# Four neighbouring weight rows on each partition, and activations written in chunk order

## The edit

A weight unit is the same 512 rows as before, but now partition p holds the rows 4p to 4p + 3 of the unit, one run of 16 KB in DRAM, where it held rows p, 128 + p, 256 + p and 384 + p, four runs of 4 KB. So chunk k of the tile now holds the rows 4p + k. To meet it, VectorE writes each half of a normed row, and each half of an activation row, in the same order: column 4p + k of a half goes to place 128k + p. The normed row is now written by two instructions of 512 columns instead of one of 1024, and the two instructions of `activate` write (the second one also reads one operand) with steps of 128 elements, four elements deep. ScalarE waits for eight instructions in place of four before it stores the normed rows. No instruction of TensorE changes.

```diff
@@ -283,17 +283,24 @@
 
             return ap.unsqueeze(2).to_broadcast([ap.shape[0], ap.shape[1], n])
 
+        def natural(rows):
+
+            return rows.rearrange("t (p k) -> t p k", k=KU)
+
+        def by_chunk(rows):
+
+            return rows.rearrange("t (k p) -> t p k", k=KU)
+
         weight = [a["w_gate"], a["w_gate"], a["w_up"], a["w_up"], a["w_down"], a["w_down"]]
         ring_of = [0, 4, 1, 2, 5, 3]
 
         def unit_src(at, u):
 
-            k = (u % 2) * KU
             whole = weight[u][0].rearrange("e d n -> (e d n)")
-            return whole[bass.ds(at, D * D)].rearrange("(k p n) -> p k n", p=P, n=D)[:, k:k + KU, :]
+            return whole[bass.ds(at, D * D)].rearrange("(h p kn) -> h p kn", h=2, p=P)[u % 2]
 
         def unit_tile(u):
-            return ring[ring_of[u]][:].rearrange("p (k n) -> p k n", k=KU)
+            return ring[ring_of[u]][:]
 
         def half_unit(ap, p):
 
@@ -575,7 +582,7 @@
                 s.activation(rstd[:, t:t + 1], rstd[:, t:t + 1], ACT.Sqrt).then_inc(rooted, 1)
 
             act.dma_start(sums[0:SEQ, :].rearrange("(t p) d -> p t d", p=P), hx[:]).then_inc(sums_set, 16)
-            act.wait_ge(h_rows_set, NT)
+            act.wait_ge(h_rows_set, 2 * NT)
             act.dma_start(normed_rows.rearrange("(t p) d -> p t d", p=P), normed[:, :, :]).then_inc(normed_stored, 16)
 
             act.wait_ge(top_set, 1)
@@ -661,7 +668,12 @@
                 v.tensor_scalar(rstd[0:n, t:t + 1], sq[0:n, t:t + 1], 1.0 / D, EPS, ALU.mult, ALU.add).then_inc(var_set, 1)
                 dve.wait_ge(rooted, done + 1)
                 then(v.reciprocal(rstd[0:n, t:t + 1], rstd[0:n, t:t + 1]))
-                if weight is not None:
+                if then_set is h_rows_set:
+                    for c in (slice(0, COLS), slice(COLS, D)):
+                        v.scalar_tensor_tensor(out=by_chunk(dst[:, c]), in0=natural(src[:, c]),
+                                               scalar=rstd[0:n, t:t + 1], in1=natural(weight[:, c]), op0=ALU.mult,
+                                               op1=ALU.mult).then_inc(then_set, 1)
+                elif weight is not None:
                     v.scalar_tensor_tensor(out=dst, in0=src, scalar=rstd[0:n, t:t + 1], in1=weight, op0=ALU.mult,
                                            op1=ALU.mult).then_inc(then_set, 1)
                 else:
@@ -923,12 +935,13 @@
                         def activate(h):
 
                             c = slice(h * COLS, (h + 1) * COLS)
-                            v.tensor_scalar(act_t[:, c], bank[2 + h][0:CAP, :], LIMIT + 1.0, 1.0 - LIMIT, ALU.min,
-                                            ALU.max).then_inc(up_capped, 1)
+                            v.tensor_scalar(by_chunk(act_t[:, c]), natural(bank[2 + h][0:CAP, :]), LIMIT + 1.0,
+                                            1.0 - LIMIT, ALU.min, ALU.max).then_inc(up_capped, 1)
                             dve.wait_ge(up_capped, A * 2 + (h + 1))
                             dve.wait_ge(glu_set, A * 2 + (h + 1))
-                            v.scalar_tensor_tensor(out=act_t[:, c], in0=glu_t[:, c], scalar=GLU_LIMIT,
-                                                   in1=act_t[:, c], op0=ALU.min, op1=ALU.mult).then_inc(act_set, 1)
+                            v.scalar_tensor_tensor(out=by_chunk(act_t[:, c]), in0=natural(glu_t[:, c]),
+                                                   scalar=GLU_LIMIT, in1=by_chunk(act_t[:, c]), op0=ALU.min,
+                                                   op1=ALU.mult).then_inc(act_set, 1)
 
                         def act_low_out(h):
```

## The program it belongs to

```python
def expert_block(args):
    toks, e = args
    xb = h_pad[toks]
    gate = jnp.minimum(xb @ w_gate[e] + b_gate[e], SWIGLU_LIMIT)
    up = jnp.clip(xb @ w_up[e] + b_up[e], -SWIGLU_LIMIT, SWIGLU_LIMIT)
    glu = gate * jax.nn.sigmoid(SWIGLU_ALPHA * gate)
    return ((up + 1.0) * glu) @ w_down[e] + b_down[e]
```

## Where the time went without the edit

| what | value |
|---|---|
| median time of 3 runs | 1418.68 us |
| the profiled execution: its time, and its span | 1418.45 us, 1416.7 us |
| mean granted TensorE clock, share of full speed | 0.976 |
| TensorE busy | 1362.3 us, 96% |
| VectorE busy | 1161.4 us, 82% |
| ScalarE busy | 897.7 us, 63% |
| chain that ended last: TensorE, DMA, VectorE, ScalarE | 94%, 3%, 1%, 1% |
| chain by line: the products with the high weights (L1170), with the low weights (L1176) | 50%, 25% |
| rounding of the weights on ScalarE (L567), 388 times: idle before it | 0.0 us |
| a unit of gate weights (2048 KB) from issue to landing, median | 9.3 us |

### Profiler output for the unedited kernel

One profiled execution on the slowest core, in us unless ns is written; L12 is line 12 of the kernel. 1 busy time (PEld: TensorE's weight loads), 2 busy tenths in 40 slices (PEclk: granted clock), 3 DMA queues, 4 the chain that ended last, 5 costly groups with the idle time before them and its releaser, 6 DMA issues.

```text
span 1416.7 us, 18286 instructions
## 1 busy us (share of the span) xinstructions
PE 1362.3 (96%) x6513; PEld 901.1 (64%) x6513; DVE 1161.4 (82%) x1112; ACT 897.7 (63%) x816; POOL 313.8 (22%) x201
## 2 busy tenths in 40 slices
PE   6999995999999999999999999999999999999995
PEld 5887444666666666666666666666666666666663
DVE  5766127788888888888888888888888888888885
ACT  4133104577777777777777777777777777777774
POOL 2900001122212221222122212221222122212220
PEclk9899995999999999999999999999999999999998
DMA  8002814999999999999999999999999999999984
GB/s 266 1 1 88 342 39 158 343 370 370 367 370 370 370 371 371 372 370 370 371 367 368 370 364 372 368 363 376 367 373 370 371 366 368 375 368 371 369 290 140
DMA packets 119713, 451.84 MB, mean 319 GB/s; under 512 B 6077, under 2 KB 7770, under 8 KB 119690
## 3 DMA queue, kind: packets, MB, share of 16 engines
q1 hardware_dynamic: 109738, 423.72, 79.6%
q0 software_dynamic: 6464, 21.96, 6.4%
q10 hardware_dynamic: 3488, 5.85, 1.3%
HBM read 434.41 MB, written 17.10 MB: 319 GB/s over the span
## 4 chain that ended last, share of the span: by engine, by line
PE 94%; DMA 3%; DVE 1%; ACT 1%; issue 1%; SPq 0%; ACTq 0%; POOL 0%; POOLq 0%; DVEq 0%
PE bank L1170 50%; PE bank L1176 25%; PE bank L1098 4%; PE bank L972 3%; PE bank L1157 3%; PE bank L999 3%; PE bank L992 3%; DMA ring<-in_w_in 1%; DMA wout<-in_w_out 1%; PE bank L1038 1%; PE bank L1046 0%; PE bank L1037 0%; PE bank L1047 0%; DMA sums<-y_both,to_row 0%; ACT high_of L567 0%
## 5 line engine op out<-in xcount | busy, mean ns | idle before, releaser
L789 DVE TENSOR_TENSOR ring_low<-ring,high_of 128x2048 fp32r<-128x2048 f32 x388 | 870.5, 2292 | 106.2 <-ACT high_of L567 106.2
L567 ACT ACTIVATE high_of<-ring 128x2048 fp32r<-128x2048 f32 x388 | 713.2, 1911 | 0.0
L1170 PE MATMUL bank<-high_of,x_split 128*80 128x512 f32 x2080 | 537.8, 400 | 0.0
L1170 PEld LDWEIGHTS bank<-high_of,x_split 128*80 128x80 f32 x2080 | 303.9, 149 | 161.7 <-issue 1.5
L1176 PE MATMUL bank<-ring_low,x_split 128*80 128x512 f32 x1040 | 283.3, 394 | 0.0
L455 POOL TENSOR_TENSOR pace<-steps 1x1 f32<-1x1 f32 x67 | 78.4, 1170 | 879.8 <-ACT y_both L635 569.8
L1170 PE MATMUL bank<-high_of,act_split 128*80 128x512 f32 x1024 | 262.7, 398 | 0.0
L1176 PEld LDWEIGHTS bank<-ring_low,x_split 128*80 128x80 f32 x1040 | 153.8, 148 | 87.0 <-issue 0.4
L1170 PEld LDWEIGHTS bank<-high_of,act_split 128*80 128x80 f32 x1024 | 151.4, 148 | 84.7
L635 ACT ACTIVATE y_both<-bank,gate_c 80x512 f32<-80x512 f32 x64 | 40.3, 680 | 213.1 <-PE bank L1176 213.1
L1176 PE MATMUL bank<-ring_low,act_split 128*80 128x512 f32 x512 | 139.2, 394 | 0.0
(11 more groups left out here) (187 smaller groups left out, 840.4 us busy)
## 6 DMA issues: line engine op xcount, KB each, us to landing
ring<-in_w_gate SPq DMA_DIRECT2D x66, 2048.0 KB, 9.3
ring<-in_w_up SPq DMA_DIRECT2D x64, 2048.0 KB, 9.3
ring<-in_w_down SPq DMA_DIRECT2D x64, 2048.0 KB, 8.7
ring<-in_w_in SPq DMA_DIRECT2D x2, 2048.0 KB, 16.8
wout<-in_w_out SPq DMA_DIRECT2D x2, 2048.0 KB, 13.7
hx<-in_x SPq DMA_DIRECT2D x4, 512.0 KB, 4.4
sums<-hx ACTq DMA_DIRECT2D x1, 2048.0 KB, 8.8
normed_rows<-work ACTq DMA_DIRECT2D x1, 2048.0 KB, 11.9
```

The costliest lines, as they stand in the source:

```text
L567: s.activation(half_unit(high_of[buffer], p), half_unit(ring[ring_of[u]], p), ACT.Copy).then_inc(high_set, 1)
L789: v.tensor_tensor(half_unit(ring_low[at], p), half_unit(ring[at], p), half_unit(high_of[buffer], p), ALU.subtract).then_inc(low_set, 1)
L1170: mm(bank[first_bank + h][0:CAP, :], x[:, k0 + k, :], wh[:, k, h * COLS:(h + 1) * COLS], start=False, stop=False)
```

## A guess before measuring

The prediction took TensorE to set the time in the loop over the experts. It summed 1418.7 us plus 0 to 1 us, with no gain from longer runs, to a forecast of 1418.8 us, range 1414.5 to 1428 us.

## Measured

About level: a run takes 0.49% more time than it did.

The changed kernel took 1425.22 us, the median of 5 runs (1424.84 to 1426.98), beside 1417.75 us for the kernel before (5 runs, 1416.64 to 1419.08). The ratio is 1.0049, with a 95% interval of 1.0037 to 1.006: slower by about 7 us. The profiled execution has a span of 1423.4 us, where that of before has 1416.7.

What follows compares the result with a forecast made beforehand.

Steps and rivals of the forecast that it cites:

- likeliest case: Whole kernel: a time within 0.2% of the kernel before, chance 0.69; the forecast time was 1418.8 us.
- TensorE sets the time and the transfers have room, so longer runs bring nothing: Loop over the experts: TensorE busy throughout, nobody on the chain waits for a landing; expected gain 0 us.
- Stepped writes most likely run at the same pace: VectorE's activation in each expert: if strided writes keep their pace, nothing reaches TensorE.
- way to slower: Activation: 0.35 us more per instruction, 0.2 us for each of 32 experts, 1425 us; slower by over 0.2% had chance 0.23.
- An expert has 0.68 us of room ahead of the first transpose, about 0.5 us of it usable: Between the first half's activation end (303.72 us) and its transpose (304.40): 0.68 us of room, part of it signalling.
- What exceeds the room reaches TensorE in full: Ahead of the first transpose: 0.7 us more meets about 0.5 us of usable room, costing 0.2 us per expert.
- Splitting the normed rows costs a few tenths, little of it on the chain: Before the loop, rows written once for each of four tiles: a few tenths of a microsecond, little reaching the chain.
- The low part of DOWN_0 has more room: The next need after the first transpose, at 309.98 us, was claimed to have more room.

## Review

### Why the prediction was right in its range and wrong in its likeliest case

The main cause of the measured outcome: VectorE's activation instructions became slow because they step through SBUF, 1.07 and 1.10 us instead of 0.68 and 0.69, and in the first expert of each loop body (four experts) that delay reached TensorE in full: the loop lost 0.76 us seven times in thirty experts, 5.35 us. With the old loads and only VectorE's part of the change the kernel took 1424.62 us, beside 1418.34 for the kernel before; with the new loads alone it took 1417.69 us.

- *TensorE sets the time and the transfers have room, so longer runs bring nothing.* Right. With the 16 KB runs alone the ratio was 0.9995 (0.9985 to 1.0005), though queue 1 moved a third of the packets and a unit of gate weights lands 0.4 us earlier in the changed kernel. ScalarE's rounding waits for no landing in either profile, so an earlier landing has nobody to serve.
- *Stepped writes most likely run at the same pace.* Wrong, and this is the step of the forecast of 1418.8 us that failed; slower by over 0.2% had a chance of 0.23, and the kernel came out slower by 0.49%. The prediction had the warning in its hands, a reduction with steps that took 1037 ns where a plain operation on as many elements took 692, and put 0.35 us for each instruction only in its way to slower. Measured were 0.39 and 0.41 us. The reduction's excess was probably the steps too: another reduction of the kernel before, of 416 elements in order from PSUM, took 585 ns, 1.41 ns for each element, where the one with steps took 2.03 and the plain operation 1.35. That is an argument and not a test, as the memory differs.
- *An expert has 0.68 us of room ahead of the first transpose, about 0.5 us of it usable.* Read from an ordinary expert, and wrong twice. There the room is larger: 0.78 us more ended in an idle weight load of 0.26 us and cost the matmuls nothing. The first expert of a body had none: its activation already ended as late as TensorE could take, after ScalarE's table load (1.28 us) at the head of the body. Thirty experts took 5.35 us longer, all of it in seven experts, 0.76 us each.
- *The way to slower, 0.2 us in each of 32 experts, would give 1425 us.* The total was met (1425.22 us), the route was not: seven times 0.76 us (5.35 us) and not 32 times 0.2 (6.4 us). That the two sums come out so near is luck, and so is the agreement at 1425 us; 1.35 of the 6.7 us between the two profiled spans lie outside these thirty experts, and 0.95 of them were there before the loop and do not come from the changed instructions. That the loss depends on the room and not on VectorE's busy time shows with bodies of eight experts, where TensorE itself has a gap at each head: the matmuls never waited for the activation, and 31 experts took 1123.70 us without the change and 1123.63 with it.
- *What exceeds the room reaches TensorE in full.* The way to slower reckoned so, and at the heads it holds, with a room of about nothing. With the steps moved so that one instruction of the pair stayed slow (1073 ns) and the other ran at 679 ns, the loss in thirty experts fell from 5.35 to 2.65 us, and the kernel took 1420.54 us beside 1418.34.
- *Splitting the normed rows costs a few tenths, little of it on the chain.* The last tile took 2.04 us instead of 1.29, so the cost was 0.75 us for a tile and 3.0 us for all four, not a few tenths; little of it on the chain was right, as the start of the loop came at most 0.15 us later than the router products before it explain (1.10 us against 0.95).
- *The low part of DOWN_0 has more room.* Right: TensorE began its loads for it in the changed kernel without idle time, in the first expert of a body too.

That the head of the body is the place is shown by the traces and by the bodies of eight. That the table load is what made that expert late is argued from the traces: the load (1.28 us) stands on the chain of the changed kernel, followed by rounding, activation and transpose, and VectorE is 0.8 us later at the head in the kernel before too. No run took the load away by itself. That steps alone slow VectorE is shown for a read from SBUF; the slow writes had steps of 512 bytes in runs of four elements, and no run parts the two.

The rule of the Trainium skill that bears on this is in the page "SBUF — State Buffer", in the section on the DMA port swizzle (Door 1): SBUF is accessed in lines of 16 bytes, and an access that goes on to a new line pays for it. The trace agrees: the writes with steps of 512 bytes took 1072 ns, and the SBUF reads with steps of 16 bytes took 1073 ns, where accesses without steps took 678 and 687. The same section gives 4 fp32 as how far one can stride for free; there the measurement differs and decides, as the reads with a step of just 4 float32 elements were not free. By the rows here the penalty is 0.75 to 0.80 ns for an element (0.39 us or 0.41 us over 512).

### What to carry to other kernels

Before a layout change moves a permutation onto an engine that seems to have time, price the permuting instructions by the nearest row with steps, and look for the room in the worst pass of the loop, not in a typical one: the first expert of each body had none, and a delay of 0.8 us passed there in full. If a step must be somewhere, put it on a read from PSUM; there a step of 16 bytes cost nothing in this kernel (679 ns against 678). And longer DRAM runs are worth asking for only where something on the chain waits for a landing.

### What the runs showed of the hardware that was not expected

- VectorE, 80 x 512 float32: a PSUM read with steps of 16 bytes took 679 ns, as without steps (678); an SBUF read with the same steps took 1073 ns (687), and an SBUF write with steps of 512 bytes, four elements at a time, 1072 ns (678). An instruction that both read and wrote SBUF with those steps of 512 bytes took 1097 ns, hardly more than with one stepped access.
- An idle time of 0.26 us in TensorE's weight loads left the matmuls without a gap; one of 1.01 us left 0.54 us.
- A loop body of eight experts in place of four cost 13 us in all: TensorE idled up to 2.7 us (kernel before) or 2.9 us (changed kernel) at the head of a body, with no cause that the profile shows, and behind one such gap the matmuls came more slowly (eight in 3.50 us instead of 2.00 in the kernel before), which makes 4.1 to 4.5 us at each of its three heads (3.0 to 4.7 in the changed kernel).
